# RMS factors of all rows made across 1024 columns instead of in columns of 128 rows

**Profiler page.** One profiled execution on the slowest core, in us unless ns is written; L12 is line 12 of the kernel. 1 busy time (PEld: TensorE's weight loads), 2 busy tenths in 40 slices (PEclk: granted clock), 3 DMA queues, 4 the chain that ended last, 5 costly groups with the idle time before them and its releaser, 6 DMA issues.

```text
span 484.5 us, 6302 instructions; the slowest of 8 cores (479.8 to 484.5 us)
## 1 busy us (share of the span) xinstructions
PE 473.9 (98%) x2238; PEld 404.0 (83%) x2238; DVE 346.9 (72%) x647; ACT 274.1 (57%) x412; POOL 86.6 (18%) x44
## 2 busy tenths in 40 slices
PE   8999999999999999999999999999999999999992
PEld 7888888898998888888888888888899988888882
DVE  3597736163487989998998997546985565587893
ACT  5657745153475555556457457565945544676771
POOL 0000000006105355545545551000000000000000
PEclk9888898899988888888888888999999999988887
DMA  6668951633177788878788856769159436998903
GB/s 196 165 198 239 256 165 45 176 90 106 45 244 248 259 266 289 255 221 262 248 267 265 260 177 175 199 147 299 28 115 313 147 101 181 338 342 294 315 6 89
DMA packets 36780, 97.24 MB, mean 201 GB/s; under 512 B 4556, under 2 KB 7372, under 8 KB 36748
## 3 DMA queue, kind: packets, MB, share of 16 engines
q1 hardware_dynamic: 32780, 89.88, 59.3%
q10 hardware_dynamic: 3968, 6.95, 5.7%
HBM read 94.97 MB, written 1.58 MB: 199 GB/s over the span
## 4 chain that ended last, share of the span: by engine, by line
PE 96%; DMA 1%; ACT 0%; SPq 0%; DVE 0%; issue 0%; DVEq 0%; ACTq 0%
PE bank L1341 27%; PE bank L1343 27%; PE bank L1345 27%; PE bank L1401 3%; PE bank L1492 2%; PE bank L1447 2%; PE bank L1449 2%; PE bank L1448 2%; PE bank L1540 2%; DMA x_gained<-x_turned 1%; PE bank L1528 1%; PE bank L1550 0%; PE bank L1498 0%; PE bank L1694 0%; PE bank L1689 0%; PE bank L1618 0%
## 5 line engine op out<-in xcount | busy, mean ns | idle before, releaser
L655 ACT ACTIVATE w_hi<-w_raw 128x512 fp32r<-128x512 f32 (+2 forms) x124 | 101.3, 821 | 77.5 <-PE bank L1345 61.0
L971 DVE TENSOR_TENSOR w_lo<-w_raw,w_hi 128x512 fp32r<-128x512 f32 (+2 forms) x102 | 95.2, 944 | 50.3 <-ACT w_hi L655 50.1
L1341 PE MATMUL bank<-w_hi,hn_hi 128*128 128x512 f32 (+2 forms) x304 | 112.2, 405 | 0.0
L1345 PE MATMUL bank<-w_hi,hn_lo 128*128 128x512 f32 (+2 forms) x304 | 111.2, 402 | 0.0
L1343 PE MATMUL bank<-w_lo,hn_hi 128*128 128x512 f32 (+2 forms) x304 | 111.1, 401 | 0.0
L1345 PEld LDWEIGHTS bank<-w_hi,hn_lo 128*128 128x128 f32 x304 | 63.5, 209 | 11.0
L1343 PEld LDWEIGHTS bank<-w_lo,hn_hi 128*128 128x128 f32 x304 | 63.5, 209 | 10.8
L1341 PEld LDWEIGHTS bank<-w_hi,hn_hi 128*128 128x128 f32 x304 | 63.4, 209 | 10.9
L611 POOL TENSOR_TENSOR w_lo<-w_raw,w_hi 128x1024 fp32r<-128x1024 f32 (+1 forms) x22 | 51.5, 2341 | 73.1 <-ACT w_hi L655 43.5
L1341 PE MATMUL bank<-hn_hi,w_hi 128*128 128x512 f32 x124 | 42.7, 420 | 0.2 <-DVE hn_lo L950 0.2
L1343 PE MATMUL bank<-hn_lo,w_hi 128*128 128x512 f32 x124 | 42.5, 419 | 0.0
(11 more groups left out here) (217 smaller groups left out, 749.1 us busy)
## 6 DMA issues: line engine op xcount, KB each, us to landing
w_raw<-w_stream SPq DMA_DIRECT2D x57, 512.0 KB, 5.7
w_raw<-w_stream SPq DMA_DIRECT2D x64, 256.0 KB, 4.6
x_gained<-x_turned SPq DMA_DIRECT2D x15, 512.0 KB, 7.6
w_raw_own<-w_stream SPq DMA_DIRECT2D x14, 512.0 KB, 5.3
w_raw_out<-w_stream SPq DMA_DIRECT2D x12, 512.0 KB, 6.3
w_raw_early<-w_stream SPq DMA_DIRECT2D x9, 512.0 KB, 6.3
w_raw_early<-w_stream SPq DMA_DIRECT2D x16, 256.0 KB, 6.5
w_raw_idx<-w_stream SPq DMA_DIRECT2D x5, 512.0 KB, 5.2
```

Source lines behind the costliest of these rows:

```text
L655: act.activation(w_hi[:, n % NW, 0:w], raw, ACT.Copy).then_inc(s.w_high, 1)
L971: dve.tensor_tensor(dst, raw, hi.bitcast(F32), ALU.subtract).then_inc(s.w_low_dve, 1)
L1341: pe.matmul(d, hi, r, start=start, stop=False, skip_group_check=mixed)
L1345: last = pe.matmul(d, lo, r, start=False, stop=stop, skip_group_check=mixed)
```

**Old kernel.**

- median of 2 runs: 495.47 us (486.33 to 504.6)
- profiled execution: 486.29 us, slowest core's span 484.5 us
- spans of the cores: 479.8 to 484.5 us
- granted TensorE clock: 0.889 to 0.904
- PE busy: 473.9 us (98%)
- DVE busy: 346.9 us (72%)
- ACT busy: 274.1 us (57%)
- POOL busy: 86.6 us (18%)

**Reference program.**

```python
EPS = 1e-6
def rms_norm(x, g):
    xf = x.astype(jnp.float32)
    y = xf * lax.rsqrt(jnp.mean(xf * xf, axis=-1, keepdims=True) + EPS)
    return (y * g.astype(jnp.float32)).astype(x.dtype)

hn = rms_norm(h, g_norm[layer])
proj = hn @ w_in[layer]
(aq, ak, av, bq, bk, bv, iq, ik, iw, cq, gate) = jnp.split(proj, split_points, axis=-1)
# sparse attention: the indexer's scores choose the keys
sc = relu(einsum('bqhd,bsd->bqhs', iqb, ik) * IDX_DIM ** -0.5)
isc = einsum('bqh,bqhs->bqs', iwb * IDX_HEADS ** -0.5, sc)
_, idx = lax.top_k(isc, topk)
mkv = rms_norm(mem, g_mem[layer]) @ w_mem_kv[layer]
```

**Change tried.** The squares' sum gets EPS times D/128 in each element with the last addition, and is split in a high part (ScalarE) and a low part (VectorE). Four matmuls with a stationary matrix of 128 x 128 ones give the sums of all 1024 rows in `two[1]` (banks 2 and 3), the same in every partition. ScalarE takes the root of 1024 columns, VectorE their reciprocal and the refinement, in `rstd_b` itself. Where factors are wanted in columns, eight multiply-and-reduce operations with the identity pick them out of `rstd_b`. The two columns of `mem` keep the old way. Core of the diff (the new semaphores are left out):

```diff
@@ -438,7 +443,11 @@
         iq_dup = at("iq_dup", [P, IH, 2, CHUNK], F32, X + 8 * KB)
         iqT_mix = at("iqT_mix", [P, IH, P], F32R, X + 8 * KB)
         iqT_hi = at("iqT_hi", [P, IH, P], F32R, X + 10 * KB)
-        rstd_w = at("rstd_w", [P, NB + 2, P], F32, X + 12 * KB)
+        xs_hi = at("xs_hi", [P, SEQ], F32R, X + 16 * KB)
+        xs_lo = at("xs_lo", [P, SEQ], F32R, X + 8 * KB)
+        ones_w = at("ones_w", [P, P], F32R, X + 4 * KB)
+        fix_w = at("fix_w", [P, SEQ], F32, X + 8 * KB)
+        rstd_w = at("rstd_w", [P, 2, P], F32, X + 16 * KB)
         ikT_hi = at("ikT_hi", [P, SEQ], F32R, X + 12 * KB)
         ikT_lo = at("ikT_lo", [P, SEQ], F32R, X + 17 * KB)
         ikT = at("ikT", [P, SEQ], F32, X + 26 * KB)
@@ -468,7 +477,6 @@
         maskb = small("maskb", NCHUNK)
         maska = small("maska", 4)
         ssq = small("ssq", NPIECE)
-        ones = small("ones", 1)
         ms, rms, rstd, rfix = (small(n, NB + 2) for n in ("ms", "rms", "rstd", "rfix"))
         rs = small("rs", 3)
         iw = small("iw", IH)
@@ -602,7 +610,6 @@
             pool.wait_ge(s.ident_zero, 1)
             pool.affine_select(out=ident[:, :], in_=ident[:, :], compare_op=ALU.not_equal, fill=1.0, base=0,
                                pattern=[[-1, P]], channel_multiplier=1).then_inc(s.ident_ready, 1)
-            pool.memset(ones[:, :], 1.0).then_inc(s.ident_ready, 1)
 
             def low(n):
                 pool.wait_ge(s.w_high, n + 1)
@@ -616,7 +623,7 @@
                     low(n + NW - 1)
                 if n == T_IK:
 
-                    pool.wait_ge(s.rb_copied, 3)
+                    pool.wait_ge(s.wide_done, 4)
                     pool.wait_ge(s.bk_evA, BH)
                     pool.wait_ge(s.bk_evD, BH)
                     for h in range(BH):
@@ -760,8 +767,15 @@
 
                     act.activation(warm[:, 1:2], ident[:, 0:1], ACT.Sqrt)
                 if n == T_IQ + 1:
-                    act.wait_ge(s.ms_done, 2)
-                    act.activation(rms[:, :], ms[:, :], ACT.Sqrt).then_inc(s.rt_done, 1)
+                    act.wait_ge(s.ms_done, 1)
+                    act.activation(rms[:, NB:], ms[:, NB:], ACT.Sqrt).then_inc(s.rt_done, 1)
+                if n == T_IQ - 3:
+                    act.wait_ge(s.xsq_added, KT - 1)
+                    act.activation(xs_hi[:, :], xsq_sum[:, :], ACT.Copy).then_inc(s.xs_high, 1)
+                if n == T_IK - NW + 1:
+
+                    act.wait_ge(s.x_summed, 1)
+                    act.activation(rstd_b[:, 0:SEQ], two[1], ACT.Sqrt, scale=1.0 / D).then_inc(s.wide_root, 1)
                 if n in (T_IQ - 1, T_IQ):
 
                     for h in range(BH - 1) if n < T_IQ else (BH - 1,):
@@ -773,12 +787,11 @@
                 if n == RSTD_AT + 1:
 
                     act.wait_ge(s.rb_ready, 1)
-                    act.activation(rstd_b[:, 0:512], bank[2], ACT.Copy).then_inc(s.rb_copied, 1)
-                    act.activation(rstd_b[:, 512:1024], bank[3], ACT.Copy).then_inc(s.rb_copied, 1)
                     act.activation(rstd_b[:, 1024:1280], bank[4][:, 0:NMEM], ACT.Copy).then_inc(s.rb_copied, 1)
                 if n == T_IK:
 
                     act.wait_ge(s.w_used, T_IK)
+                    act.wait_ge(s.rs_ready, 1)
                     for r in range(2):
                         act.activation(iq_dup[:, :, r, :], chunks(bank[0][:, 0:IH * CHUNK], IH), ACT.Copy, scale=rs[:, 0:1])
                     act.activation(iw[:, :], bank[0][:, IH * CHUNK:IQW], ACT.Copy, scale=rs[:, 1:2]).then_inc(s.iq_ready, 1)
@@ -974,7 +987,12 @@
                 dve.wait_ge(s.xsq_done, k + 1)
                 if k >= 2:
                     dve.wait_ge(s.xsq_added, k - 1)
-                dve.tensor_tensor(xsq_sum[:, :], xsq_sum[:, :], xsq[:, k % 2, :], ALU.add).then_inc(s.xsq_added, 1)
+                if k < KT - 1:
+                    dve.tensor_tensor(xsq_sum[:, :], xsq_sum[:, :], xsq[:, k % 2, :], ALU.add).then_inc(s.xsq_added, 1)
+                else:
+
+                    dve.scalar_tensor_tensor(out=xsq_sum[:, :], in0=xsq_sum[:, :], scalar=EPS * D / P, in1=xsq[:, k % 2, :], op0=ALU.add,
+                                             op1=ALU.add).then_inc(s.xsq_added, 1)
 
             def x_low_quarter(q):
                 dve.wait_ge(s.x_high, q + 1)
@@ -1016,8 +1034,12 @@
             x_add(KT - 1)
             dve.wait_ge(s.sq_done, NPIECE)
             dve.tensor_reduce(ms[:, NB:NB + 2], ssq[:, :].rearrange("p (b i) -> p b i", i=2), AX.X, ALU.add).then_inc(s.ssum_done, 1)
+            dve.memset(ones_w[:, :].bitcast(F32), 1.0)
             for n in range(T_IQ, T_IQ + NW - 1):
                 low(n)
+                if n == T_IQ:
+                    dve.wait_ge(s.xs_high, 1)
+                    dve.tensor_tensor(xs_lo[:, :], xsq_sum[:, :], xs_hi[:, :].bitcast(F32), ALU.subtract).then_inc(s.xs_low, 1)
             for h in range(BH):
                 if h < BH - 1:
                     dve.wait_ge(s.bk_done, h + 1)
@@ -1030,29 +1052,49 @@
 
             dve.wait_ge(s.ssum_done, 1)
             dve.tensor_scalar(ms[:, NB:NB + 2], ms[:, NB:NB + 2], 1.0 / D, EPS, ALU.mult, ALU.add).then_inc(s.ms_done, 1)
-            dve.wait_ge(s.x_summed, 1)
-            dve.tensor_scalar(ms[:, 0:NB], bank[1][:, 0:NB], 1.0 / D, EPS, ALU.mult, ALU.add).then_inc(s.ms_done, 1)
             low(T_IQ + NW)
             dve.wait_ge(s.rt_done, 1)
-            dve.reciprocal(rstd[:, :], rms[:, :]).then_inc(s.rstd_done, 1)
-            refine(rstd[:, :], ms[:, :], rfix[:, :], s.rstd_done, 0)
-            dve.scalar_tensor_tensor(out=rstd[:, :], in0=rfix[:, :], scalar=1.5, in1=rstd[:, :], op0=ALU.add,
+            dve.reciprocal(rstd[:, NB:], rms[:, NB:]).then_inc(s.rstd_done, 1)
+            refine(rstd[:, NB:], ms[:, NB:], rfix[:, NB:], s.rstd_done, 0)
+            dve.scalar_tensor_tensor(out=rstd[:, NB:], in0=rfix[:, NB:], scalar=1.5, in1=rstd[:, NB:], op0=ALU.add,
                                      op1=ALU.mult).then_inc(s.rstd_ready, 1)
-            dve.wait_ge(s.rstd_ready, 1)
-            for i, scale in enumerate((IDX_SCALE, IW_SCALE, BC_SCALE)):
-                dve.tensor_scalar(rs[:, i:i + 1], rstd[:, OWN:OWN + 1], scale, None, ALU.mult)
             low(T_IQ + NW + 1)
             low(T_IQ + NW + 2)
-            for b in range(NB + 2):
-                if b == NB // 2:
-                    low(T_IQ + NW + 3)
-                last = dve.tensor_copy(rstd_w[:, b, :], rstd[:, b:b + 1].to_broadcast([P, P]))
+            dve.wait_ge(s.rstd_ready, 1)
+            dve.wait_ge(s.x_summed, 1)
+            for t in range(2):
+                last = dve.tensor_copy(rstd_w[:, t, :], rstd[:, NB + t:NB + t + 1].to_broadcast([P, P]))
             last.then_inc(s.rstd_wide, 1)
-            for n in range(T_IK, T_IK + NW):
+            low(T_IQ + NW + 3)
+            low(T_IK)
+
+            rstd_rows = rstd_b[:, 0:SEQ]
+            dve.wait_ge(s.wide_root, 1)
+            dve.reciprocal(rstd_rows, rstd_rows).then_inc(s.wide_done, 1)
+            dve.wait_ge(s.wide_done, 1)
+            dve.tensor_tensor(fix_w[:, :], rstd_rows, rstd_rows, ALU.mult).then_inc(s.wide_done, 1)
+            dve.wait_ge(s.wide_done, 2)
+            dve.scalar_tensor_tensor(out=fix_w[:, :], in0=fix_w[:, :], scalar=-0.5 / D, in1=two[1], op0=ALU.mult, op1=ALU.mult)\
+               .then_inc(s.wide_done, 1)
+            dve.wait_ge(s.wide_done, 3)
+            dve.scalar_tensor_tensor(out=rstd_rows, in0=fix_w[:, :], scalar=1.5, in1=rstd_rows, op0=ALU.add, op1=ALU.mult)\
+               .then_inc(s.wide_done, 1)
+            dve.wait_ge(s.wide_done, 4)
+            dve.wait_ge(s.ident_ready, 1)
+            for b in range(NB):
+
+                last = dve.tensor_tensor_reduce(xsq_sum[:, P * b:P * b + P], rstd_b[:, P * b:P * b + P], ident[:, :], 1.0, 0.0, ALU.mult, ALU.add,
+                                                rstd[:, b:b + 1])
+            last.then_inc(s.rstd_ready, 1)
+            dve.wait_ge(s.rstd_ready, 2)
+            carry()
+            for i, scale in enumerate((IDX_SCALE, IW_SCALE, BC_SCALE)):
+                last = dve.tensor_scalar(rs[:, i:i + 1], rstd[:, OWN:OWN + 1], scale, None, ALU.mult)
+            last.then_inc(s.rs_ready, 1)
+            for n in range(T_IK + 1, T_IK + NW):
                 low(n)
 
             dve.wait_ge(s.w_used, T_IK + 1)
-            dve.wait_ge(s.rb_copied, 3)
             for i in range(2):
                 dve.tensor_tensor(ikT[:, 512 * i:512 * i + 512], bank[6 + i], rstd_b[:, 512 * i:512 * i + 512], ALU.mult)\
                    .then_inc(s.ikT_ready, 1)
@@ -1633,7 +1675,8 @@
                 if n == T_AK:
                     pe.wait_ge(s.iq_ready, 1)
                     turn(bank[1], [iq_dup[:, h, :, :].rearrange("p a b -> p (a b)") for h in range(IH)], s.iq_turned)
-                    pe.wait_ge(s.rb_copied, 3)
+                    pe.wait_ge(s.rb_copied, 1)
+                    pe.wait_ge(s.wide_done, 3)
                 if n == T_3A:
```

(21 more changed lines are left out.)

**Predicted.** TensorE, busy for 98% of the span, was taken to bound the kernel. 486.3 - 1.7 saved + 1.5 for the hole, and a few tenths for a late weight split, gave 486.3 us, range 484.4 to 489.5 us.

**After the run.** The kernel now needs 1.6% more time.

The changed kernel takes 494.86 us in the median of 11 runs (492.95 to 496.33). The kernel before, timed beside it, takes 487.26 us in the median of 10. The ratio is 1.016, with a 95% interval of 1.014 to 1.0179: 7.8 us slower (6.8 to 8.7 us).

The account below looks back on a forecast made before the run.

Parts of the forecast that it names:

- 1.7 us of TensorE's work saved: At the sums of squares and transposes: four matmuls and two transposes replace sixteen passes and ten transposes, saving 1.66 us.
- a hole of 1.5 us at the first index scores: TensorE wants ikT's low parts and mixed queries from 131.1 us, gets them at 132.7 us, waits about 1.5 us.
- the factors in rows: VectorE's chain: start near 110.4 us, reciprocal, three 1024-column operations of 1.22 us; factors stand at about 120.9 us.
- four matmuls of 512 columns: TensorE's new sums of the squares: 0.235 us each, 0.94 us together, for sixteen passes of 1.68 us.
- The reciprocal of 1024 columns: On VectorE: 6.5 ns a column from the 2- and 10-column reciprocals, about 6.7 us for 1024.
- the estimate of 2.5 us for the picks and scaled factors: On VectorE behind the wide chain: eight picks and three scaled factors, 2.5 us, so queries can be scaled at 123.4 us.
- hold each other up: Slow end: VectorE and GpSimd delay each other, TensorE waits for queries and low parts, some 5 us; time 490 us.
- a reciprocal of 8.5 us: Slow end, on VectorE: the wide reciprocal takes 8.5 us instead of 6.7, part of the way to 490 us.
- GpSimd's late end at 130.4 us: GpSimd's four scalings begin near 120.9 us instead of 112.97, need 9.47 us and end at 130.4 us.
- the low parts: ikT's low parts, made in 1.22 us only after GpSimd's scalings end; mixed queries follow in 1.1 us, before first scores.

**Why the prediction was wrong.**

It forecast 486.3 us, no change: 1.7 us of TensorE's work saved, and a hole of 1.5 us at the first index scores. Measured were 494.86 us, 1.016 times the kernel before.

**The main cause.** Behind the new wide chain VectorE picks the factors of 8 x 128 rows out with eight small operations that read two operands from SBUF. GpSimd starts its four scalings of `bkT`, 2.4 us each, at the same instant. The two take turns: four of the eight picks took 2.41 or 2.48 us instead of 0.28. The scaled query factors, expected 2.5 us behind the factors in rows, came 10.8 us behind them (122.04 to 132.8 us), and TensorE stood still for 6.9 us on every core. With GpSimd scaling one column instead of 1024 and VectorE's chain unchanged, TensorE did not wait there and the kernel was at 1.000 (0.9972 to 1.0027) of the kernel before, against 1.0165 (1.0126 to 1.0204) for the changed kernel in the same comparison. The hold-up, with what it brings on, is the loss.

**Which operations are held.** With the identity in PSUM, so that a pick reads one operand from SBUF, all eight took 0.28 or 0.29 us beside GpSimd, and the weight splits behind them, with two operands in SBUF, were held instead (6.62 us for three, 1.89 undisturbed). With the scalings put behind the picks, three splits took 8.39 us. It isn't the pick, the custom operation or the shared rows of factors. The Trainium skill, "SBUF — State Buffer", section "SBUF: two separate sides", states it as an "exclusive lock" between GpSimd and a VectorE operation "with two SBUF inputs (only against a GpSimd op that reads SBUF)", held for the whole instruction. This case's traces agree: held picks of 2.4 us beside scalings of 2.4 us, while MATCH_REPLACE8 with its one large operand kept 1.21 us inside a GpSimd operation of 2.39 us, and picks of 0.28 us ran beside a GpSimd operation that only writes.

**What was right.** TensorE's work did shrink as summed: four matmuls of 512 columns took 0.91 us (0.94 forecast) instead of 1.68, and two transposes stand where ten were. Where nothing is held up (GpSimd scaling one column), sums to first score took 27.6 us instead of the kernel before's 29.3, both at a granted clock of 1.00: 1.7 us less, as forecast. The reciprocal of 1024 columns took 6.54 us, over five times a multiplication of that size (1.22 us); 6.7 had been worked out from the 2- and 10-column ones. The factors in rows stood 16.4 us after the sums' first matmul (17.5 forecast).

**The step that failed** is the estimate of 2.5 us for the picks and scaled factors: the operations were costed by size alone, as if VectorE had SBUF to itself, and GpSimd's move to the same moment was used only for its own end. It measured 10.8 us; with GpSimd scaling one column it measured 2.1 us, so as a size without GpSimd the estimate was sound. That the engines "hold each other up" stood in the forecast only as the way to a slow end, together with a reciprocal of 8.5 us that did not come, with some 5 us of waits and 490 us, still short of what was measured; and the trace of the kernel before could have priced it: its split of 1024 columns took 1.94 us beside GpSimd and 1.23 us alone. The hole of 1.5 us at the first scores, forecast from GpSimd's late end at 130.4 us, did not come: TensorE waited earlier in its program, at the turn of the queries, until 133.97 us, when GpSimd's scalings had been over for 2.2 us, and it never waited for the low parts. Where the wait for the queries was taken away (one pick operand in PSUM), 1.5 us of waits for the splits, 0.4 us at the first score and 0.6 us right behind it came in its place.

**The clock added to it,** a term that the forecast's sum did not have. After the 6.9 us of standing still TensorE's granted clock averaged 0.52 from 134 to 138 us. From the turn of the queries to the first score it took 8.13 us (133.97 to 142.10); before, 6.19 us (126.53 to 132.72) at a clock of 1.00. The sum of the stretch is -1.7 + 6.9 + 1.9 = 7.1 us, which is what the two traces differ by there; the time differs by 7.8 us (6.8 to 8.7).

**What stays open.** The saving of 1.7 us, seen in the stretch, did not show in the time where nothing was held up (1.000, with 0.9963 just outside its interval; 0.9987, with 0.9963 inside, when the reciprocal was cut). The two kernels in which the collision was moved also came out a few tenths of a per cent slower than had been expected. The changed kernel and its four variants wait 0.2 to 0.9 us for VectorE at the first transpose of the gated output, which the kernel before does not. That may be part of it; its cause was not tried.

**What to carry to other kernels.**

Before work is moved to VectorE, list which of its operations read two operands from SBUF, and what GpSimd does at that moment: each of them can cost a whole GpSimd instruction (2.4 us for a pick of 0.28 us here), so eight small ones cost more than their size tells. Moving one engine's start moves the collision, not just its end; putting one operand in PSUM takes an operation out of it. A long hole in TensorE's work is dearer than its length, since the matmuls behind it ran at the lower clock: 1.9 us here on 6.9 (2.7 us in the later comparison). With GpSimd's scalings put behind the picks, holes of at most 1.1 us each, 3.4 us together, left the clock at 1.00.

**What the runs showed of the hardware that had not been expected.**

- When both engines have such work queued, they take strict turns: one pick of 0.28 us, one scaling of 2.4 us, four times. The small operations get through at the rate of the large ones.
- GpSimd loses as well: its four scalings took 10.82 us with splits of 0.69 us between them, 9.47 us alone.
- A GpSimd operation that only writes did not hold VectorE up: while `kst` was filled with zeros (131.67 to 132.61 us), three picks with both operands in SBUF took 0.28 us each.
